# Reordering the vector, scalar and matrix queues around the last projected chunk of a hybrid attention layer

### What is the reference?

```python
h = rmsnorm(x, g_pre_mix)                          # x: 2048 x 1024
qa, ka, va, qb, kb, vb = split(h @ w_in)           # 8+8 query heads, 2+2 key/value heads of 64
q = axial_rope(rmsnorm(qa, gq)); k = axial_rope(rmsnorm(ka, gk))
out_a = softmax(q @ k.T * 64**-0.5) @ va           # all 2048 keys, 4 query heads share a key head
s = qb @ kb.T * 64**-0.5 + bias                    # 384-key band around each block of 128 queries
out_b = softmax_with_sink(s, sink) @ vb
x = x + rmsnorm(concat(out_a, out_b) @ w_o, g_post_mix)
u = relu(rmsnorm(x, g_pre_ffn) @ w_up)
x = x + rmsnorm((u * u) @ w_down, g_post_ffn)
```

### What was edited?

- `reduce_first(5)`, the fifth of the six first maxima inside the slots (counted from zero), is issued at slot 20 ahead of that slot's posts instead of at slot 21; a `low` of block 2 goes behind slot 21's post.
- For the last unit, `turned_products` waits for its squares (`head_squared`) alone and no longer for `keep_values`; `keep_values` waits until the products are made and is issued later on ScalarE, and `low_values` gets the wait for the copied values.
- Behind the last slot the VectorE and TensorE queues are reordered: the last post, the last first maximum and the first scores are issued earlier, `weigh` of the last block and `max_products(1, 0)` later.
- Early in the kernel the low parts of the query weight pieces (`low(dve, 15)`) and `low_turned(3)` are issued ahead of `query_products`, and `low_values(U_AROUND)` later. In slots 1 and 2 the low part of an x piece changes its place.

```diff
@@ keep_values (ScalarE)
+        if n == UNITS - 1:
+            act.wait_ge(products_added, norm_number(len(POSTS) - 1) - Q_POSTS)
@@ turned_products (VectorE)
-        dve.wait_ge(v_hi_made, n + 1 if n < U_QA else n - 1)
+        if n < UNITS - 1:
+            dve.wait_ge(v_hi_made, n + 1 if n < U_QA else n - 1)
+        else:
+            dve.wait_ge(head_squared, norm_number(p) - (Q_POSTS - 1))
@@ low_values (VectorE)
+        if n == UNITS - 1:
+            dve.wait_ge(v_hi_made, n - 1)
@@ on_vector, first part
         low(dve, 11)
-        low_values(dve, U_AROUND)
         add_and_scale(dve, nc.vector, 3)
         low_turned(dve, 2)
         low(dve, 12)
         low(dve, 13)
+        low_values(dve, U_AROUND)
         query_means(dve)
         low(dve, 14)
+        low_turned(dve, 3)
+        low(dve, 15)
         query_products(dve)
-        low(dve, 15)
-        low_turned(dve, 3)
@@ attend_beside
+    AHEAD = 5
+    LAST_AT = FIRST_AT[AHEAD] + 1
@@ on_scalar
         proj["square_heads"](act, LAST_POST)
-        proj["keep_values"](act, UNITS - 1)
         window["exponentials"](act, LAST, 1)
         window["keep_o"](act, LAST - 1)
         window["high"](act, LAST, 0)
+        proj["keep_values"](act, UNITS - 1)
         proj["keep_turned"](act, LAST_POST)
@@ on_vector, in the slots
             if z in (1, 2):
-                low(dve, x_piece(0) + z - 1)
+                if z == 1:
+                    low(dve, x_piece(0))
                 for p in range(QA_POST + 1 + 2 * z, QA_POST + 3 + 2 * z):
                     proj["low_turned"](dve, p)
+                if z == 2:
+                    low(dve, x_piece(0) + 1)
...
-                    if z == at + 5 + j and (n, j) != (0, 1):
+                    if z == at + 5 + j and (n, j) != (0, 1) and z != LAST_AT:
                         window["low"](dve, n, j)
...
-                if z == at + (i > 1) and i not in SOON:
+                if z == at + (i > 1) and i not in SOON and i != AHEAD:
                     world["reduce_first"](dve, i)
+            if z == FIRST_AT[AHEAD]:
+                world["reduce_first"](dve, AHEAD)
...
                 proj["chunk_post_on_vector"](dve, CHUNK_POST + u - 1)
+            if z == LAST_AT:
+                window["low"](dve, LAST - 1, 1)
@@ on_vector, behind the slots
         proj["turned_products"](dve, LAST_POST)
+        proj["chunk_post_on_vector"](dve, LAST_POST)
         world["reduce_first"](dve, FIRSTS - 2)
-        proj["chunk_post_on_vector"](dve, LAST_POST)
+        window["low"](dve, LAST, 0)
         proj["low_values"](dve, UNITS - 1)
+        proj["low_turned"](dve, LAST_POST)
+        world["reduce_first"](dve, FIRSTS - 1)
+        world["reduce"](dve, 1, 0)
         window["finish"](dve, LAST - 1)
-        window["low"](dve, LAST, 0)
-        world["reduce"](dve, 1, 0)
-        world["reduce_first"](dve, FIRSTS - 1)
-        proj["low_turned"](dve, LAST_POST)
@@ on_tensor, behind the slots
         window["fold_o"](pe, LAST - 1)
+        proj["turn"](pe, LAST_POST)
         window["turn_probs"](pe, LAST, 1)
-        proj["turn"](pe, LAST_POST)
+        world["multiply_first"](pe, FIRSTS - 1)
+        window["turn_probs"](pe, LAST, 2)
         world["max_products"](pe, 1, 0)
-        world["multiply_first"](pe, FIRSTS - 1)
+        world["turn_first_max"](pe)
+        world["scores"](pe, 0, 0)
         window["weigh"](pe, LAST, 0)
-        window["turn_probs"](pe, LAST, 2)
-        world["turn_first_max"](pe)
         window["weigh"](pe, LAST, 1)
-        world["scores"](pe, 0, 0)
         world["max_products"](pe, 1, 1)
```

### Where does the old version spend its time?

One profiled execution on the slowest core, in us unless ns is written; L12 is line 12 of the kernel. 1 busy time (PEld: TensorE's weight loads), 2 busy tenths in 40 slices (PEclk: granted clock), 3 DMA queues, 4 the chain that ended last, 5 costly groups with the idle time before them and its releaser, 6 DMA issues.

```text
span 445.9 us, 6344 instructions; the slowest of 8 cores (435.3 to 445.9 us)
## 1 busy us (share of the span) xinstructions
PE 433.9 (97%) x2223; PEld 368.2 (83%) x2223; DVE 324.2 (73%) x491; ACT 266.5 (60%) x424; POOL 122.0 (27%) x114
## 2 busy tenths in 40 slices
PE   8999999999988999999999999999999999999994
PEld 8878888999986777778878898888888888888873
DVE  2664987989788987986567976778677766666634
ACT  4656757887736867888875554652665444444421
POOL 2031352535422695979790000000000000000000
PEclk9988888888888888999999999999999999999998
DMA  8996597989210013111023619663666665555302
GB/s 236 284 290 218 162 266 204 259 220 258 98 49 0 0 30 112 44 54 45 4 90 130 191 53 241 197 230 113 218 195 226 218 199 188 193 187 182 117 0 94
DMA packets 23900, 67.94 MB, mean 152 GB/s; under 512 B 4244, under 2 KB 6165, under 8 KB 23870
## 3 DMA queue, kind: packets, MB, share of 16 engines
q1 hardware_dynamic: 23632, 67.47, 49.9%
q10 hardware_dynamic: 238, 0.07, 0.1%
HBM read 66.47 MB, written 1.06 MB: 151 GB/s over the span
## 4 chain that ended last, share of the span: by engine, by line
PE 77%; issue 9%; DVE 5%; POOL 3%; POOLq 3%; ACT 3%; DVEq 1%; ACTq 0%
PE ps L1839 14%; PE ps L116 11%; PE ps L118 11%; PE ps L117 11%; PE ps L1840 7%; PE ps L1472 3%; PE ps L1482 3%; PE ps L1382 3%; PE ps L685 3%; PE ps L1383 2%; POOLq L1258 2%; PE ps L1361 2%; PE ps L665 2%; PE ps L627 1%; POOL sb_head_rstd L382 1%
## 5 line engine op out<-in xcount | busy, mean ns | idle before, releaser
L241 DVE TENSOR_TENSOR sb_ring<-sb_raw,sb_ring 128x1024 fp32r<-128x1024 f32 x80 | 95.3, 1221 | 20.3 <-ACT sb_ring L226 19.9
L1839 PE MATMUL ps<-sb_kt,sb_ring 128*128 128x512 f32 (+1 forms) x280 | 93.0, 382 | 0.0
L226 ACT ACTIVATE sb_ring<-sb_raw 128x1024 fp32r<-128x1024 f32 x84 | 84.9, 1046 | 2.5 <-DMA sb_raw<-in_x_chunks 1.7
L1840 PE MATMUL ps<-sb_kt,sb_ring 128*128 128x256 f32 (+1 forms) x280 | 75.7, 270 | 0.0
L1839 PEld LDWEIGHTS ps<-sb_kt,sb_ring 128*128 128x128 f32 x280 | 52.5, 187 | 9.8
L1840 PEld LDWEIGHTS ps<-sb_kt,sb_ring 128*128 128x128 f32 x280 | 53.0, 189 | 1.4
L116 PE MATMUL ps<-sb_ring,sb_act_t 128*128 128x512 f32 x128 | 50.7, 396 | 0.4 <-DVE sb_act_t L1772 0.4
L1735 POOL TENSOR_TENSOR sb_m_rstd<-sb_m_var,sb_half 128x1 f32<-128x1 f32 x2 | 1.1, 548 | 181.7 <-DVE sb_m_var L1815 181.7
L117 PE MATMUL ps<-sb_ring,sb_act_t 128*128 128x512 f32 x128 | 50.6, 396 | 0.0
L118 PE MATMUL ps<-sb_ring,sb_act_t 128*128 128x512 f32 x128 | 50.6, 395 | 0.0
L1263 POOL TENSOR_TENSOR sb_arena<-sb_arena,sb_ring 128x1024 f32<-128x1024 f32 x20 | 47.8, 2388 | 8.3 <-ACT sb_ring L1287 6.9
(11 more groups left out here) (197 smaller groups left out, 911.8 us busy)
## 6 DMA issues: line engine op xcount, KB each, us to landing
sb_raw<-in_w_up SPq DMA_DIRECT2D x32, 512.0 KB, 4.4
sb_raw<-in_w_down SPq DMA_DIRECT2D x32, 512.0 KB, 5.1
sb_arena<-in_x_rows SPq DMA_DIRECT2D x16, 512.0 KB, 8.1
sb_raw<-in_x_chunks SPq DMA_DIRECT2D x12, 512.0 KB, 8.4
sb_raw<-in_w_o SPq DMA_DIRECT2D x8, 512.0 KB, 4.4
sb_raw<-in_w_in SPq DMA_DIRECT2D x5, 512.0 KB, 6.4
sb_ring_landing<-in_w_in SPq DMA_DIRECT2D x4, 512.0 KB, 8.4
sb_ring_landing<-in_x_chunks SPq DMA_DIRECT2D x4, 512.0 KB, 11.4
```

The lines of the kernel that those rows point to most:

```text
L226: nc.scalar.activation(hi, value, ACT.Copy).then_inc(hi_made, 1)
L241: nc.vector.tensor_tensor(lo, value, hi.bitcast(F32), ALU.subtract).then_inc(lo_made, 1)
L1839: nc.tensor.matmul(product(m)[:, :, tokens], ring[:, slot, 0, w], h_t[:, :, kk, tokens], start=kk == 0, stop=False)
L1840: done = nc.tensor.matmul(product(m)[:, 0, tokens], ring[:, slot, 1, w], h_t[:, 0, kk, tokens], start=False, stop=kk == KT - 1)
```

### How fast was the old version?

| what | before |
|---|---|
| two timed runs | 449.08 and 485.02 us (median 467.05) |
| profiled execution | 447.68 us |
| span of its slowest core (7) | 445.9 us |
| spans of the cores | 435.3 to 445.9 us |
| PE busy, slowest core | 433.9 us (97%) |
| PEld / DVE / ACT / POOL busy | 83% / 73% / 60% / 27% |

### Did it help?

Slower: a run takes 1.4% more time than it did.

| what | before | changed |
|---|---|---|
| median of the timed runs | 449.05 us (20 runs) | 451.7 us (21 runs) |
| lowest, highest | 441.27, 485.02 us | 450.2, 475.94 us |
| profiled execution | 447.68 us | 451.55 us |
| span of its slowest core | 445.9 us (core 7) | 449.7 us (core 2) |
| ratio to before | | 1.0145, 95% interval 1.0104 to 1.0187 |

The change makes the kernel slower: 451.7 / 449.05 is 1.006 by the medians. The ratio of 1.0145 is larger because it counts only the fastest runs of each kernel, and one run of the kernel before at 441.27 us set the mark for its side. The repeat, 1.0047, agrees with the medians. All are under 2%.

The account below looks back on a forecast made before the run. The prediction took TensorE to bound the kernel, on the slow-clocked core. Savings of 1.3 + 0.5, about 1.8 us of some 448.4, gave 446.6 us; it predicted 446.5 us, range 441 to 450.5.

Parts of the forecast that it names:

- The moves in the query stage: Query stage: reordered VectorE work takes nothing from the slow-clocked core, whose TensorE is full; may help full-clock cores.
- The fifth first maximum: Window slots: issued some 2.4 us earlier, ahead of the posts, it saves the last window block's 1.3 us wait whole.
- The reordered end: Behind the last slot: last reduction and first scores start earlier, moved weighings cost back their filling; gain 0.3 to 0.7 us.
- The other side: Whole kernel: denser queue keeps the clock low longer; a fifth more of the 10.6 us lost ends at about 449.5 us.
- The sum: Whole kernel: 1.3 + 0.5, about 1.8 us off some 448.4, giving 446.6 us; predicted 446.5, range 441 to 450.5.

### Why was the prediction wrong?

The main cause of the slowdown is one moved line in the query stage: the low values of the neighbour chunk were put behind the low parts of two query pieces (2.74 us on VectorE), and the second query product has to wait until they are made, since it writes over the PSUM banks that they are read from. TensorE waits 2.0 us for them on the slowest core and 2.0 to 2.5 us on full-clock cores, and behind the wait the slowest core's granted clock falls from 0.81 to the 1.2 GHz level (0.50 in windows of 1 us), which cost another 1.4 us. With that line alone put back, the ratio to the kernel before was 1.0012 (0.9974 to 1.0049), and the mean span of the cores, over runs with all eight at full clock, lay 0.75 us below that of the kernel before; the changed kernel, repeated on a chip at full clock, has 1.0047 (1.0029 to 1.0066) and lies 2.1 us above. With the line put ahead of one of the two query pieces the wait was 0.6 to 1.2 us and the ratio 1.001 (0.9987 to 1.0034).

- **"The moves in the query stage take nothing from the slow-clocked core, whose TensorE is full there."** This is the step that failed. That TensorE is full says only that no gain is to be had there. It was full because everything it waits for came in time. The low values were ready at 45.6 us on core 2 and wanted at 49.4, 3.8 us of slack, and the move put them 7.5 us later, at 53.2. Of this 1.5 us is the later start of that execution; the other 6.0 less the slack are 2.2 us, and the product follows its transpose 2.27 us later than before. The forecast looked at what the moves could save and never at which semaphore the moved line counts up. The line alone, moved in the kernel before, made a wait of 2.1 to 2.5 us on every core and a ratio of 1.0034 (1.0007 to 1.0062).
- **The fifth first maximum (number 5, counted from zero), issued ahead of its slot's posts, gives its whole 1.3 us.** Right. The wait of the window scores is gone from the trace, and the stretch from the fifth maximum's product to the next-to-last one's shrank by 1.55 us on core 2 and by 1.15 on full-clock cores. With the low values and the whole end as before, and so with this move the main one left, the kernel took 440.04 us beside 441.53, ratio 0.9971 (0.9946 to 0.9996).
- **The reordered end gives 0.3 to 0.7 us, as the weighings moved behind the first scores cost back about what they filled before.** Wrong in sum, because a term is missing. Where the clock does not fall, full-clock cores show the forecast: 1.15 us gained between the products of the last two first maxima (5.2 to 4.1 us), 0.1 lost up to the first score and 0.6 lost on the scores with the weighings among them (82.0 to 82.6 us), some 0.5 gained. But TensorE now idles 0.9 and 0.7 us ahead of the first scores on core 2 (1.25 and 0.7 at full clock) with hardly any matmul between. Behind this the clock falls to the 1.2 GHz level for some 3.5 us, on two to eight of the eight cores, which costs 1.1 to 1.7 us at full clock and 1.0 to 1.3 at 0.81. On core 2 the end gave 1.1 us up to the first score (1.21 less 0.10) and lost 1.7 on the scores. With the low values back, the cores took 436.22 us on average, over runs with all eight at full clock, with the new end and 436.20 with the old one: no gain.
- **The other side, a denser queue that keeps the clock low for longer.** Not what happened. The long stretch at 0.81 lasted about 160 us in both kernels. The clock that cost time was the short fall behind idle stretches. The price put on this side, about 449.5 us, does not follow either: a fifth of the 10.6 us between the cores is 2.1, which gives 448.7 with the 1.8 saved and 450.5 without. The Trainium skill, "TensorE: Matmul & The Clock Gate", in "What's actually happening", says that an idle array is gated to 1.2 GHz and that activity releases it. The traces agree: 0.50 of 2.4 GHz behind the wait in windows of 1 us, and no fall when the same wait was filled with matmuls that nobody reads.
- **The sum, 446.5 us with a range of 441 to 450.5.** Measured: 451.7. On core 2 the terms are -1.55 for the fifth maximum, -1.1 for the end up to the first score, +2.3 for the new wait, +1.4 for the fall of the clock behind it and +1.7 for the scores (1.0 to 1.3 of it the second fall, the rest the weighings), 2.7 us in all. The forecast had only the first term and the end as a whole, as -1.8.

### What carries over to other kernels?

Before a line is moved back in an engine's queue, look up who waits for the semaphore that it counts up, and compare its slack with what is put ahead of it: here 3.8 us of slack stood against 6.0 us of delay, of which the two low parts were 2.74 and the rest the steps of the rotation ahead of them, the low part of a transpose and waits for ScalarE. A TensorE that never waits is no safe place for a move, as all that can happen there is loss. And a wait of 2 us costs nearly double when the clock falls behind it (1.4 us more at 0.81, 1.5 to 1.8 at full clock); where it can't be removed, matmuls that nobody reads kept the clock here. The average core was 1.05 us better with them, measured across two chips. The same holds for work that fills short waits, as the weighings did at the end: moved away, it can leave idle stretches behind which the clock falls.

### What did the runs show of the hardware?

- **Which waits the clock fell behind.** A single wait of 0.6 to 1.2 us never did it in the query stage (none of eight cores), one of 2.1 to 2.5 us did it on three of eight cores with the line moved alone and on six of eight in the changed kernel. The end's 1.2 and 0.7 us with little between them did it on two to eight of eight cores, by run. At full clock a fall shows as one window of 5 us at 0.66, or spread over two, so it takes at most 1.7 us (5 x 0.34); stretches with and without it differ by 1.5 to 1.8 us in the query stage and 1.1 to 1.7 behind the end. The same code has cores with and without it in one execution, and what decides between them no run here shows.
- **The stretch at 0.81 has a length, and takes cores by twos.** Core 2 of the kernel before (windows of 5 us):

```profile
10.00:15.00 5.00, 5.00 (x24) 1.00 1.01 316
15.00:20.00 5.00, 5.00 (x20) 0.82 0.98 249
...
175.00:180.00 5.00, 5.00 (x22) 0.93 0.00 0
180.00:185.00 5.00, 4.65 (x21) 1.00 0.03 2
```

and core 4 of the changed kernel:

```profile
55.00:60.00 5.00, 5.00 (x23) 1.00 1.01 257
60.00:65.00 5.00, 4.32 (x31) 0.83 1.00 320
...
215.00:220.00 5.00, 5.00 (x26) 0.85 0.01 3
220.00:225.00 5.00, 5.00 (x29) 1.00 0.00 0
```

About 160 us each, from 15 and from 60 us on, and then full clock although TensorE stays as busy. In the kernel before, cores 2, 3, 6 and 7 had it and 0, 1, 4 and 5 had not. The Trainium skill, "TensorE: Matmul & The Clock Gate", in "Seeing it yourself", tells of a limiter that takes a whole die to 13/16 and holds it while the load lasts; the 0.81 agrees, the whole die and the holding don't, as half a die had it and it ended under load.
- **The chip matters more than the change.** The kernel before took 449.05 us on the chip of the result and 441.53 and 441.23 us on the two others, where most executions ran without the stretch at 0.81. Only ratios from one chip could be compared.
